# A hybrid encoder layer on eight cores: later feed-forward rows and the mixer's keys transposed by DMA instead of TensorE

### What is the reference?

```python
def _retention_one_direction(q, k, v, log_gamma, strict):
    ...
    s = jnp.einsum('bhncd,bhnmd->bhncm', q, k) * dmat[None, :, None].astype(dt)
    intra = jnp.einsum('bhncm,bhnme->bhnce', s, v)
    ...

def _conv_gated_mlp(h, w_up, conv_w, conv_b, w_down):
    hid = h @ w_up
    c = hid.shape[-1]
    hid = lax.conv_general_dilated(
        hid, conv_w.reshape(CONV_W, 1, c), window_strides=(1,),
        padding=((CONV_W // 2, CONV_W // 2),),
        dimension_numbers=('NWC', 'WIO', 'NWC'), feature_group_count=c) + conv_b
    a, b = jnp.split(hid, 2, axis=-1)
    return (jax.nn.gelu(a) * b) @ w_down

def reference(...):
    ...
        h = _rmsnorm(x, g_pre_mix)
        proj = h @ w_in
        q, k, v, g, u, sv, a_ret, a_sgu = jnp.split(proj, ..., axis=-1)
        y_ret = _retention_branch(q, k, v, g, ret_decay_logit, w_ret_o)
        y_sgu = _sgu_branch(u, sv, sgu_ln_g, sgu_ln_b, w_spatial, b_spatial, w_sgu_o)
        merged = jax.nn.sigmoid(a_ret) * y_ret + jax.nn.sigmoid(a_sgu) * y_sgu
        x = x + _rmsnorm(merged @ w_out, g_post_mix)
        h2 = _rmsnorm(x, g_pre_ffn)
        x = x + _rmsnorm(_conv_gated_mlp(h2, w_up, conv_w, conv_b, w_down), g_post_ffn)
```

### What does the change do?

The 27 later rows are transposed by a transposing DMA transfer from `q_xn` straight into `HB` or `stash`, issued from SyncE's queue behind the output store of the same period, and VectorE scales the columns there in place, at step 8 (step 10 in the first period) instead of step 6. The keys of a super-tile are transposed by one transposing transfer from DRAM, issued behind the last score product of the super-tile before; the plain load of `kc` stays, since the scaled keys need it. `HB` gets rows of 544 elements with the tokens from element 16 on, and two small buffers move.

```diff
-GAP = 16
+GAP = 304
+HW = 544
+H0 = 16
...
-    k_scr = dscr("k_scr", [NST, 128, CPS * 512])
+    k_scr = dscr("k_scr", [S, 512])
...
-            kT = sb1("kT", [128, CPS, 4, 128], BF16)
+            kT = sb1("kT", [128, 4, T], BF16)
...
-            HB0 = sb2("HB_0", [128, 8, 514], BF16)
+            HB0 = sb2("HB_0", [128, 8, HW], BF16)
...
-                return HB[t % 2][:, :, 1 + c * 128:129 + c * 128]
+                return HB[t % 2][:, :, H0 + c * 128:H0 + (c + 1) * 128]
...
+                def load_kT(j):
+                    e.dma_start_transpose(out=kT[:], in_=k_scr[j * T:(j + 1) * T, :]).then_inc(d_kt, 16)
...
+                def columns(g):
+                    t, c = divmod(g, 4)
+                    e.wait_ge(f_xn, g + 1)
+                    if c > 0:
+                        e.wait_ge(f_halo, 2 * t)
+                        if t >= 2:
+                            e.wait_ge(f_up, STEPS * (t - 1))
+                    else:
+                        e.wait_ge(f_cp, t - 1)
+                        e.wait_ge(f_halo, 2 * t - 2)
+                    e.dma_start_transpose(out=hb_dst(g), in_=qxn[:]).then_inc(d_ht, 16)
...
+                load_kT(0)
                 for j in range(NST + 1):
...
                             e.wait_ge(g_kz, NCHUNK + 4 * j + 4)
-                            e.wait_ge(p_kt, 4 * j + 4)
-                            e.dma_start(out=kc[:].rearrange("p c n -> p (c n)"), in_=k_scr[j + 1]).then_inc(d_k, 16)
+                            e.dma_start(out=kc[:], in_=k_scr[(j + 1) * T:(j + 2) * T, :].rearrange(
+                                "(c p) n -> p c n", p=128)).then_inc(d_k, 16)
                         load_w(j, 'RO0')
+                        if j + 1 < NST:
+                            e.wait_ge(p_s, 4 * j + 4)
+                            load_kT(j + 1)
                         load_w(j, 'SO1')
...
                         e.dma_start(out=out[d * 128:(d + 1) * 128, :], in_=xbuf('y', d)[:]).then_inc(
                             d_ost[use['y', d] % 3], 16)
+                    if front_of(P) is not None:
+                        columns(front_of(P))
                     if P + 1 < NPER and front_of(P + 1) is not None:
                         load_x1('f', front_of(P + 1))
...
-                                           rhs=HB[j % 2][:, kb, t * 256:t * 256 + 258], start=(kb == 0), stop=(kb == 7))
+                                           rhs=HB[j % 2][:, kb, H0 - 1 + t * 256:H0 + 257 + t * 256], start=(kb == 0), stop=(kb == 7))
...
-                        e.wait_ge(f_hb, min(FRONT0 + P, NC2))
                         if d == 0:
+                            e.wait_ge(f_hb, FRONT0)
...
-                        trans(p_kt, ('KT', j, h), kc[:, h, :], 4)
...
-                        if s == 5 and front_of(P) is not None:
-                            d = down_of(P)
-                            if d is not None and d >= 1:
-                                e.wait_ge(f_y, 2 * (d - 1) + 2)
-                            else:
-                                e.wait_ge(v_x1, 8 * NST)
-                            front(front_of(P), hb_bank(P))
...
-                        act(out=kT[:, c, :, :], in_=bankt('KT', j, c)[:, 0:512].rearrange("p (h n) -> p h n", h=4),
-                            func=AF.Identity)._wait_ge(p_kt, 4 * j + c + 1).then_inc(a_kt, 1)
...
+                def hb_scale(g):
+                    e.tensor_tensor(out=hb_dst(g), in0=hb_dst(g), in1=gcol[:, 8:16].unsqueeze(2).to_broadcast([128, 8, 128]),
+                                    op=ALU.mult)._wait_ge(d_ht, 16 * (g - FRONT0 + 1)).then_inc(f_hb, 1)
...
-                        if s == 6 and front_of(P) is not None:
-                            hb_write(front_of(P), hb_bank(P))
-                        if s == 6 and c == 3 and j + 1 < NT:
+                        if s == (10 if P == 0 else 8) and front_of(P) is not None:
+                            hb_scale(front_of(P))
+                        if s == 9 and c == 3 and j + 1 < NT:
                             halos(j + 1)
```

More of the change, by code:

```diff
@@ L190, in build_nc @@
             wu_a = {g: sb2("WUP%d" % g, [128, 8, 512], BF16) for g in (0, 5, 6, 1, 7, 2, 8, 3, 9)}
-            jk2 = sb2("jk2", [128, 512], BF16)
             sb2("gap", [128, GAP], BF16)
             actT = sb2("actT", [128, NQ, 128], BF16)
-            HB1 = sb2("HB_1", [128, 8, 514], BF16)
+            HB1 = sb2("HB_1", [128, 8, HW], BF16)
             acc = ring2("acc", 4, [128, 2, 256])
@@ L199, in build_nc @@
             WDN = sb2("WDN", [128, NJ, D], BF16)
+            jk2 = sb2("jk2", [128, 512], BF16)
             HB = [HB0, HB1]
@@ L226, in build_nc @@
             p_ht, p_k, p_v, p_kv = sem("p_ht"), sem("p_k"), sem("p_v"), sem("p_kv")
-            p_sv, p_q, p_kt, p_wo, p_u, p_g = (sem("p_sv"), sem("p_q"), sem("p_kt"), sem("p_wo"), sem("p_u"), sem("p_g"))
+            p_sv, p_q, p_wo, p_u, p_g = (sem("p_sv"), sem("p_q"), sem("p_wo"), sem("p_u"), sem("p_g"))
             p_ar, p_as, p_so, p_ro, p_s, p_o, p_yt, p_sp = (sem("p_ar"), sem("p_as"), sem("p_so"), sem("p_ro"),
                                                             sem("p_s"), sem("p_o"), sem("p_yt"), sem("p_sp"))
-            a_sq, a_xn, a_v, a_rb, a_gs, a_kt, a_u = (sem("a_sq"), sem("a_xn"), sem("a_v"), sem("a_rb"), sem("a_gs"),
-                                                      sem("a_kt"), sem("a_u"))
+            a_sq, a_xn, a_v, a_rb, a_gs, a_u = (sem("a_sq"), sem("a_xn"), sem("a_v"), sem("a_rb"), sem("a_gs"), sem("a_u"))
             a_tg, a_tr, a_ts, a_on, a_wsq = sem("a_tg"), sem("a_tr"), sem("a_ts"), sem("a_on"), sem("a_wsq")
@@ L244, in build_nc @@
             d_kst, d_vst, d_rbst, d_hst = sem("d_kst"), sems("d_vst", 4), sems("d_rbst", 2), sems("d_hst", 2)
+            d_kt = sem("d_kt")
             d_h, d_k, d_v, d_rp, d_rbc, d_xr = sem("d_h"), sem("d_k"), sem("d_v"), sem("d_rp"), sems("d_rbc", 2), sems("d_xr", 2)
             d_c2, d_xb, d_ost = sem("d_c2"), sems("d_xb", 3), sems("d_ost", 3)
-            d_gp = sem("d_gp")
+            d_gp, d_ht = sem("d_gp"), sem("d_ht")
             d_up, d_dn = sems("d_up", 11), sems("d_dn", 2)
@@ L299, in build_nc @@
                             freeq.append((slot[j - 1, jj, c][0], STEPS * (j - 1) + k + 1))
-            def hb_bank(P):
-                return banks[4 + 2 * ((P + 1) % 2)]
             def hb_dst(g):
@@ L355, in build_nc @@
                     place(('Q', j, h), BIG, v_qm, 4 * j + h + 1)
-                    place(('KT', j, h), SMALL, a_kt, 4 * j + h + 1)
                     for b in (2 * h, 2 * h + 1):
@@ L466, in sync_prog @@
                     e.wait_ge(g_rot, 2 * r + 2)
-                    e.dma_start(out=k_scr[s][:, c * 512:(c + 1) * 512], in_=kc[:, c, :]).then_inc(d_kst, 16)
+                    e.dma_start(out=k_scr[i * 128:(i + 1) * 128, :], in_=kc[:, c, :]).then_inc(d_kst, 16)
                     e.wait_ge(a_v, 2 * r + 2)
@@ L755, in tensor_prog @@
                         featmm(p_q, ('Q', j, h), wslot(j, 'Q'), h, hT)
-                        if j > 0:
-                            e.wait_ge(d_k, 16 * j)
-                        else:
-                            e.wait_ge(g_rot, 2 * NCHUNK)
-                        trans(p_kt, ('KT', j, h), kc[:, h, :], 4)
                         for b in (2 * h, 2 * h + 1):
@@ L777, in tensor_prog @@
                             e.wait_ge(v_qa, 4 * j + 4)
-                            e.wait_ge(a_kt, i + 1)
+                            if c == 0:
+                                e.wait_ge(d_kt, 16 * (j + 1))
                             free(e, 'S', i)
                             for h in range(4):
-                                ins = e.matmul(bank('S', i)[:, h * 128:(h + 1) * 128], lhsT=kT[:, c, h, :],
+                                ins = e.matmul(bank('S', i)[:, h * 128:(h + 1) * 128], lhsT=kT[:, h, c * 128:(c + 1) * 128],
                                                rhs=qT[:, h, c * 128:(c + 1) * 128], start=True, stop=True)
@@ L866, in square2 @@
                 def square2(g):
-                    if g >= FRONT0:
+                    if g == FRONT0:
                         e.wait_ge(f_ht, g)
+                    elif g > FRONT0:
+                        e.wait_ge(d_ht, 16 * (g - FRONT0))
                     elif g > 0:
@@ L1045, in hb_write @@
                 def hb_write(g, b):
[L1046 to L1050, removed]
                     e.tensor_tensor(out=hb_dst(g), in0=b.bitcast(BF16).rearrange("p (k n) -> p k n", k=8),
@@ L1053, in hb_write @@
                                         f_ht, g + 1).then_inc(f_hb, 1)
+                def hb_scale(g):
+                    e.tensor_tensor(out=hb_dst(g), in0=hb_dst(g), in1=gcol[:, 8:16].unsqueeze(2).to_broadcast([128, 8, 128]),
+                                    op=ALU.mult)._wait_ge(d_ht, 16 * (g - FRONT0 + 1)).then_inc(f_hb, 1)
                 def halos(t):
                     if t == 0:
-                        e.memset(HB[0][:, :, 0:1], 0.0).then_inc(f_halo, 1)
```

(9 more changed lines are left out.)

### Where does the old version spend its time?

One profiled execution on the slowest core, in us unless ns is written; L12 is line 12 of the kernel. 1 busy time (PEld: TensorE's weight loads), 2 busy tenths in 40 slices (PEclk: granted clock), 3 DMA queues, 4 the chain that ended last, 5 costly groups with the idle time before them and its releaser, 6 DMA issues.

```text
span 2429.0 us, 40801 instructions; the slowest of 8 cores (2394.3 to 2429.0 us)
## 1 busy us (share of the span) xinstructions
PE 2211.7 (91%) x13825; PEld 1326.6 (55%) x14069; DVE 1309.0 (54%) x2155; ACT 959.8 (40%) x1673; POOL 1025.0 (42%) x1703
## 2 busy tenths in 40 slices
PE   3777799999699999999999857899999999999998
PEld 2333345454344545454444436677777777777774
DVE  3544465553545545473646426666666666666662
ACT  4444433241223324142323325444444455454442
POOL 2343343543435354453535233344444444444443
PEclk9898899999899999999999979999999999999999
DMA  9999999669787685958655663001111111111112
GB/s 183 241 249 218 185 198 237 228 193 223 212 189 252 181 250 186 240 214 227 205 193 202 205 229 117 27 36 56 62 59 53 53 53 53 53 53 45 36 36 87
DMA packets 127622, 365.47 MB, mean 150 GB/s; under 512 B 17984, under 2 KB 65728, under 8 KB 105792
## 3 DMA queue, kind: packets, MB, share of 16 engines
q1 hardware_dynamic: 89376, 324.55, 41.3%
q0 software_dynamic: 38048, 38.31, 12.6%
HBM read 333.23 MB, written 97.78 MB: 177 GB/s over the span
## 4 chain that ended last, share of the span: by engine, by line
PE 72%; DMA 12%; DVE 4%; POOL 4%; issue 3%; ACT 3%; SPq 1%; POOLq 0%; DVEq 0%; ACTq 0%
PE pb L643 25%; PE pb L685 24%; PE pb L703 12%; PE pb L636 8%; DMA rb_scr<-Rbf 6%; DMA x_scr<-xr 2%; DMA xr<-x 2%; DVE acc L1261 2%; POOL xr L1369 1%; DMA xb<-x_scr 1%; PE pb L650 1%; PE pb L657 1%; DMA qT<-dconst 1%; ACT acc L1024 1%; DVE R L1085 1%
## 5 line engine op out<-in xcount | busy, mean ns | idle before, releaser
L685 PE MATMUL pb<-HB,WUP 128*128 128x258 bf16 x5632 | 683.6, 275 | 41.2 <-DVE acc L1261 40.0
L1261 DVE SCALAR_TENSOR_TENSOR acc<-pb,cw,acc 128x512 f32<-128x512 f32 x704 | 526.2, 749 | 356.6 <-ACT acc L1024 318.5
L685 PEld LDWEIGHTS pb<-HB,WUP 128*128 128x128 bf16 x5632 | 547.9, 98 | 193.2 <-issue 55.9
L643 PE MATMUL pb<-hT,wbuf 128*128 128x512 bf16 x2236 | 526.3, 382 | 35.6 <-DVE tmp L1158 30.1
L1450 POOL TENSOR_TENSOR actT<-acc 128x128 bf16<-128x128 f32 x704 | 298.8, 456 | 505.2 <-DVE acc L1261 488.5
L1024 ACT ACTIVATE acc<-pb,cb,cw 128x512 f32<-128x512 f32 x352 | 273.1, 776 | 443.6 <-PE pb L685 443.6
L643 PEld LDWEIGHTS pb<-hT,wbuf 128*128 128x128 bf16 x2304 | 219.5, 98 | 269.7 <-issue 40.0
L703 PE MATMUL pb<-WDN,actT 128*128 128x512 bf16 x1294 | 333.8, 379 | 6.0
L703 PEld LDWEIGHTS pb<-WDN,actT 128*128 128x128 bf16 x1408 | 136.5, 98 | 100.5
L1085 DVE SCALAR_TENSOR_TENSOR R<-R,dc,pb 128x256 f32<-128x256 f32 x240 | 100.5, 475 | 128.6 <-ACT Rbf L896 71.8
L1417 POOL TENSOR_TENSOR sg<-tmp 128x512 bf16<-128x512 f32 x64 | 81.0, 1268 | 195.7 <-DVE tmp L1229 195.7
(11 more groups left out here) (141 smaller groups left out, 2517.4 us busy)
## 6 DMA issues: line engine op xcount, KB each, us to landing
wbuf<-wblk SPq DMA_DIRECT2D x131, 1024.0 KB, 7.5
xb<-x_scr SPq DMA_DIRECT2D x64, 512.0 KB, 4.1
xr<-x SPq DMA_DIRECT2D x32, 512.0 KB, 7.8
x_scr<-xr SPq DMA_DIRECT2D x32, 512.0 KB, 6.4
out<-xb SPq DMA_DIRECT2D x32, 512.0 KB, 2.7
sg<-x SPq DMA_DIRECT2D x22, 512.0 KB, 10.5
wup_b<-w_up POOLq DMA_DIRECT2D x11, 1024.0 KB, 38.3
WUP<-wup_b SPq DMA_DIRECT2D x11, 1024.0 KB, 19.3
```

The lines of the kernel that those rows point to most:

```text
L643: ins = e.matmul(bank(*key), lhsT=w[:, kb, (b % 4) * 128:(b % 4) * 128 + 128], rhs=rhs[:, kb, :], start=(kb == 0), stop=(kb == 7))
L685: ins = e.matmul(pairs[K % 2][:, t * 512:t * 512 + 258], lhsT=WUP[ch // 4][:, kb, (ch % 4) * 128:(ch % 4) * 128 + 128], rhs=HB[j % 2][:, k ...
L1261: stt(out=a[:], in0=u[:, :, tap:tap + 256], scalar=cw[:, ch, tap:tap + 1], in1=a[:], op0=ALU.mult, op1=ALU.add).then_inc(f_cv, 1)
```

### How long did it take before?

| | us |
|---|---|
| median of 3 executions | 2467.95 (2435.91 to 2788.42) |
| time of the profiled execution | 2430.55 |
| span of its slowest core | 2429.0 |
| TensorE busy (matmul) | 2211.7 (91%) |
| VectorE busy | 1309.0 (54%) |
| GpSimd busy | 1025.0 (42%) |
| ScalarE busy | 959.8 (40%) |

### What happened to the run time?

Change in run time: +0.97%.

The changed kernel takes 2463.88 us (median of 4, 2451.25 to 2469.99); the kernel before takes 2452.35 us in the same comparison. The ratio is 1.0097 with a 95% interval of 1.0062 to 1.0132: about 1% slower, where 1 to 2% faster was forecast. The ratio leaves out executions in which the cores of one die were held at a lowered clock, so it is not the quotient of the two medians.

The account below looks back on a forecast made before the run. TensorE was taken as the limit in the feed-forward part (busy 396.32 of 400 us); 15 us saved there and 13 us in the mixer sum to -28 us, giving 2410 us as likeliest, range 2390 to 2510 us.

Parts of the forecast that it names:

- 15 us saved in the feed-forward part: Feed-forward part: 27 groups of eight transposes leave TensorE, the limit there, about 0.55 us each, about 15 us together.
- The likeliest value: Whole kernel: 2410 us; within 2% has a chance of 0.67, faster by over 2% 0.10.
- 28 us less: Whole kernel: the forecast sum of the savings in the feed-forward part and the mixer, -28 us.
- The transfers land in time: Feed-forward rows: a transposing transfer three times as slow as the plain 2.7 us store still fits the room.
- about 10.4 us of room: Feed-forward row: from the transfer's possible start near 1900.9 us to VectorE's asking near 1911.3 us.
- The feared way to the other side: Feed-forward rows: 14 us transfers stop VectorE, PSUM pairs run dry, about +67 us, 2500 us; slower by over 2%: chance 0.23.
- 13 us saved in the mixer: Mixer: 32 groups of four key transposes leave TensorE, 0.42 us each, together 13 us.
- The queue hardly feels the keys: Mixer load queue: weight loads should hardly feel the 8 key transfers of 512 KB, which have most of a super-tile to land.

### Why was the prediction wrong?

The forecast was 15 us saved in the feed-forward part and 13 us in the mixer, with transfers that land in time, and 2410 us as the likeliest. The time fell inside the stated range, but it moved the other way: 2463.88 us against 2452.35 us, a ratio of 1.0097. The likeliest value fits a start from the fastest execution of the kernel before (2435.91 us); from the median, 28 us less are 2424 us.

**The transfers land in time: right.** A later row's transposing transfer of 256 KB lands in 3.7 us (median), with about 10.4 us of room before VectorE asks for it, and VectorE never waits for it in the steady part. The feared way to the other side, transfers of some 14 us that stop VectorE in every row, did not come; the longest of the 27 landed in 13.5 us. The Trainium skill, page "VectorE: DVE Perf Modes", section "The three transpose paths", gives 1309 ns for the DMA path on one 128x128 block, an estimate of 10.5 us for eight in a row; the trace's 3.7 us for eight blocks in one transfer differs, and the measurement decides.

**15 us saved in the feed-forward part: wrong, and this is why the gain is missing.** The sum took only what leaves TensorE and gave the layout that comes with the transfer no price. In it the tokens begin at element 16, byte 32 of a row, and the up-projection, which needs one token to the left, reads from element 15. The Trainium skill, page "DMA: Bandwidth & Descriptors", section "DMA Transpose (X-bar)", lists an SBUF alignment of 32 bytes for such a transfer; no run here tried another. From element 15 each of the 5632 up-projection matmuls starts 112.5 instead of 110.0 ns after the one before, and each of the 352 steps takes 2.661 instead of 2.623 us: 352 x 0.038 = 13 us given back. The layout alone shows it: in the last super-tile (512 tokens) neither kernel transposes anything, and it takes 115.3 us instead of 113.7 us. With the new row length and places but a read from element 0 the step is 2.623 us again, so it is the place of the read in the row. The saving was also sized too large. A group of eight transposes cost 0.45 us of TensorE in two periods of four and 0.15 us in the other two, where TensorE waits 0.5 to 0.6 us for VectorE in any case: 1.2 us to a super-tile, not 4 x 0.55 = 2.2 us. So a full super-tile goes from 117.66 to 118.11 us: 44 x 0.038 = 1.67 us more, 1.2 us less. The seven after the first sum to 819.0 us before and 823.8 us after.

**13 us saved in the mixer: wrong in size, and then not seen at all.** The 0.42 us of a group of four was the span of its weight loads, which overlap the matmuls before them. In the super-tiles that ran at full clock throughout, time less TensorE's waits falls from 130.99 to 130.22 us, 0.8 us for four groups, so about 6 us in all. With the key transposes put back on TensorE it is 131.10 us. These 6 us do not show in the time. With the key transposes back on TensorE the kernel took 1.0024 of the time before (0.9977 to 1.0072); with neither transposes nor the seven later transfers it took 1.0049 (0.9988 to 1.0111). The two intervals overlap, so neither a gain nor a loss from the keys is clear of noise.

**The queue hardly feels the keys: wrong in the first super-tile.** The key transfer for the next super-tile was put into the load queue there while the DMA engines were full; on one core it held the queue for 18.7 us and TensorE then waited 4.6 us for weights. That super-tile took 117.8 us with the transfer and 112.5 us without it. The same bytes by a plain load held the queue for 0.37 us and still took 118.7 us, so it is the 512 KB at that time and not the held queue.

**Main cause of the outcome.** The main cause that is shown is the slower up-projection: reading from element 15 it gives back 13 us, more than the about 8 us that the feed-forward transposes were worth, so the gain of 15 us becomes a loss of 3.5 us (990.7 to 994.2 us). The greater part of the difference between the two profiled executions lies in the mixer, 1098.0 us before and 1116.6 us after. Of that, 4 to 5 us are the first super-tile's key transfer, and about 11 us are the fourth to the sixth of the eight super-tiles (3 x (136.5 - 132.7)). Why those three are longer is not settled. They take 132.7 to 134.8 us in the four profiles with the key transposes on TensorE, and 136.5 to 139.3 us in the four without, whether or not transfers are issued. But the long form, above 135 us and as a rule with the first x1 store landing in 6 to 9 us, is also seen on some cores with the transposes on TensorE: 25 of 96 such super-tiles have it with the transposes on TensorE and 73 of 96 without, and neighbouring cores go together, so there are few independent samples. That the saved transposes cause it was not shown.

How much of the mixer's 18.6 us the change caused at all is open too, for each of the two kernels has one profile. The mean span of the eight cores is 2410.9 us in the profiled execution before and 2429.0 us in the one after. In a later comparison it ranged from 2409.1 to 2437.9 us, 2423.9 us on average, over the 16 executions of the kernel before that enter its ratio; the four of the changed kernel average 2430.6 us. By these averages the change costs some 7 us, and the feed-forward part's 3.5 us are half of it.

### What carries over to other kernels?

When an operation moves to a transfer that brings a new layout, price the new layout for every reader of the buffer, above all for the one on the critical engine: 2.5 ns on each of 5632 matmuls cost more than 27 groups of transposes. Size what TensorE gets back from the distance of the matmuls' starts with and without the group (0.45 and 0.2 us here), not from the weight loads' span (0.54 and 0.42 us), and only in periods in which it doesn't wait for something else. A transfer put ahead of weight loads costs most where the DMA engines are full, even if its data are not needed for a long time, and whether or not its issue holds the queue (117.8 and 118.7 us against 112.5 us without it). And do not explain 18.6 us between two single profiles when the mean span of the cores ranges over 29 us from execution to execution.

### What did the runs show of the hardware?

A matmul of 258 columns and one of 260 followed each other at the same 112.5 ns when both ended past byte 544 of their row, and at 110.0 ns with 258 columns that began at byte 0: the pace depends on where in its row the moving read lies. The Trainium skill, page "SBUF — State Buffer", section "Operand start alignment", states that an operand must start at a multiple of its element size, a rule of legality and not of speed. Both starts keep to it, and the trace shows that their speeds differ by 2.5 ns to a matmul.

The issue of one transposing transfer of 512 KB held SyncE's queue for a median of 2.3 us and at most 18.7 us, where a plain load of the same bytes held it for 0.37 us in the first super-tile. The view of the keys' tile, core 6 of the changed kernel:

```profile
L491 SPq DMA_TRANSPOSE kT<-k_scr x8: 1803/2266/18691, 321.1 to 1221.8; - x8
...
DMA to landing us min/median/max: 4.3/4.7/30.3
```

The longest issue and the longest landing belong to the first super-tile, and the queue's next load waits behind them.
